# Splitting the top-k of a retrieval layer into three heads and five, with the row gathers begun 40 steps before the handover

**Profiler page.** How to read it: one execution, slowest core, us unless ns; L and a number is a source line. 1 busy time by engine, 2 the same in 40 slices (tenths; PEclk the granted TensorE clock), 3 DMA queues, 4 the chain that set the end, 5 groups by cost and what they waited for, 6 DMA issues and landing times.

```text
span 4128.0 us, 40543 instructions
## 1 busy us (share of the span) xinstructions
PE 3185.5 (77%) x12304; PEld 2295.9 (56%) x12304; DVE 2990.9 (72%) x7826; ACT 950.5 (23%) x2281; POOL 2276.1 (55%) x2063
## 2 busy tenths in 40 slices
PE   7999983688888876898888777899887784665556
PEld 6777772567767542777766443677765441222222
DVE  1222138988876799988876899877877799666766
ACT  3333110333331211433321111333321111000000
POOL 0000002666655666666755667666655667777776
PEclk9999996899999988999999988999998998787788
DMA  3222334899999999999989999999999999999999
GB/s 139 85 84 85 133 122 162 323 349 370 362 349 404 360 367 336 401 364 368 372 334 412 353 362 346 377 371 360 362 354 393 341 329 338 392 409 408 383 407 359
DMA packets 338825, 1333.79 MB, mean 323 GB/s; under 512 B 37936, under 2 KB 42416, under 8 KB 309936
## 3 DMA queue, kind: packets, MB, share of 16 engines
q0 software_dynamic: 294912, 1073.87, 68.7%
q1 hardware_dynamic: 42400, 252.61, 15.6%
q10 hardware_dynamic: 1296, 4.72, 0.3%
HBM read 1326.85 MB, written 4.19 MB: 322 GB/s over the span
## 4 chain that ended last, share of the span: by engine, by line
PE 40%; DVE 27%; POOL 12%; issue 8%; DMA 5%; DVEq 5%; ACT 2%; SPq 0%; ACTq 0%; POOLq 0%
PE main L405 19%; POOL rows L381 12%; DVE rows L1264 7%; PE main L413 7%; PE turn L468 5%; DMA rows<-ev,idx 5%; DVE acc L1287 4%; DVE late L1230 4%; PE main L581 2%; PE vbank L483 2%; DVEq L1176 2%; DVE tmi L1177 1%; DVE tmi L1182 1%; DVE merged L1180 1%; PE turn L514 1%
## 5 line engine op out<-in xcount | busy, mean ns | idle before, releaser
L381 POOL DMA_INDIRECT rows<-eu,idx x1024 | 1126.4, 1100 | 1185.7 <-DVE idx L1244 647.4
L381 POOL DMA_INDIRECT rows<-ev,idx x1024 | 1147.7, 1121 | 636.6 <-PE vbank L483 318.9
L1264 DVE CUSTOM_DVE_ANT_0 rows<-rows,hb 128x1024 f32<-128x1024 f32 x1024 | 1249.3, 1221 | 276.1 <-DMA rows<-eu,idx 259.8
L483 PE MATMUL vbank<-rows,vdiag 128*128 128x512 f32 x1664 | 971.4, 728 | 542.1 <-DMA rows<-ev,idx 365.6
L483 PEld LDWEIGHTS vbank<-rows,vdiag 128*128 128x128 f32 x1664 | 360.0, 230 | 1073.3 <-issue 801.6
L1287 DVE SCALAR_TENSOR_TENSOR acc<-rows,hact,acc 128x1024 f32<-128x1024 f32 x608 | 781.3, 1285 | 115.0 <-DMA rows<-ev,idx 100.2
L405 PE MATMUL main<-xT,ring 128*128 128x256 f32 x3584 | 805.5, 386 | 72.9 <-ACT mm L781 69.1
L405 PEld LDWEIGHTS main<-xT,ring 128*128 128x128 f32 x3584 | 695.8, 195 | 173.7 <-issue 70.5
L749 ACT ACTIVATE vdiag<-ident,hact 128x128 f32<-128x128 f32 x416 | 140.2, 391 | 531.5 <-DVE hact L1271 513.0
L581 PE MATMUL main<-late,ring 128*128 128x256 f32 x1024 | 225.9, 382 | 15.9 <-issue 15.9
L468 PE MATMUL turn<-craw_ln,cdiag 128*128 128x256 f32 x1024 | 231.7, 378 | 0.0
(11 more groups left out here) (186 smaller groups left out, 2632.6 us busy)
## 6 DMA issues: line engine op xcount, KB each, us to landing
ring<-wblocks SPq DMA_DIRECT2D x224, 1024.0 KB, 8.0
rows<-eu,idx POOLq DMA_INDIRECT x1024, 6.6
rows<-ev,idx POOLq DMA_INDIRECT x1024, 6.6
xT<-xt SPq DMA_DIRECT2D x4, 1024.0 KB, 16.9
pw<-poolw SPq DMA_DIRECT2D x16, 256.0 KB, 7.8
zy<-x SPq DMA_DIRECT2D x4, 1024.0 KB, 12.8
h_out<-acc ACTq DMA_DIRECT2D x8, 512.0 KB, 7.8
craw_ln<-ln1g SPq DMA_DIRECT2D x4, 512.0 KB, 15.2
```

Source lines behind the costliest of these rows:

```text
L381: pool.indirect_dma_start(rows[r][:, :], None, (eu, ev)[table], bass.IndirectOffsetOnAxis(ap=idx[c % 2][:, u, k:k + 1], axis=0)).then_inc( ...
L483: last = pe.matmul(vbank[half][:, :], vdiag[:, n % DIAGS, :], rows[r][:, half * 512:(half + 1) * 512], start=first, stop=False, skip_group ...
L1264: dve.tensor_tensor_reduce(r, r, hb[c % 2][:, t, :], 1.0, 0.0, ALU.mult, ALU.add, hdot[:, g % 2, k:k + 1]).then_inc(row_free, 1)
```

**Timings so far.**

| | before |
|---|---|
| median of 3 runs | 4131.28 us (4126.53 to 4136.75) |
| the profiled execution, its own time | 4129.77 us |
| its span in the trace | 4128.0 us |
| mean granted TensorE clock | 0.885 |
| TensorE busy | 3185.5 us (77%) |
| VectorE busy | 2990.9 us (72%) |
| GpSimd busy | 2276.1 us (55%) |
| ScalarE busy | 950.5 us (23%) |
| gathers of rows, bytes | 1073.87 MB in 294912 packets, 68.7% of the DMA engines' span |
| loads of weights and x, bytes | 252.61 MB, 15.6% |

**Computes.**

```python
def peer(x, w_q, sub_keys, expert_u, expert_v):
    b, l, d = x.shape
    t = b * l                                    # 1024 tokens, d = 1024
    xt = x.reshape(t, d)
    q = (xt @ w_q).reshape(t, PEER_HEADS, 2, PEER_HALF)
    s = jnp.einsum('thkc,knc->thkn', q, sub_keys)
    top_s, top_i = lax.top_k(s, PEER_TOPK)       # 16 of 128, both sides
    cand_s = top_s[:, :, 0, :, None] + top_s[:, :, 1, None, :]
    cand_i = top_i[:, :, 0, :, None] * PEER_KEYS + top_i[:, :, 1, None, :]
    best_s, best_pos = lax.top_k(cand_s.reshape(t, PEER_HEADS, 256), PEER_TOPK)
    expert_idx = jnp.take_along_axis(cand_i.reshape(t, PEER_HEADS, 256), best_pos, axis=-1)
    gate = jax.nn.softmax(best_s, axis=-1)
    # for each token: 128 rows of expert_u and 128 rows of expert_v
    h = jnp.einsum('td,thkd->thk', xt, expert_u[expert_idx])
    act = jax.nn.gelu(h, approximate=False) * gate
    return jnp.einsum('thk,thkd->td', act, expert_v[expert_idx])
```

**Patch.** The two rounds of a superchunk take heads 0 to 2 and heads 3 to 7. `EARLY` goes from 24 to 40, so a superchunk's second round ends at its row step 40. In the first superchunk the second round is woven into steps 0 to 40. TensorE and ScalarE compute query and scores of a head in turn, at other steps than before; the small tiles of the top-k hold ten (head, tile) pairs instead of eight.

```diff
-EARLY = 24
+EARLY = 40
+ROUNDS = ((0, 3), (3, 8))
+MOST = 10
...
-                if table == 0 and k == 0 and u in (0, 4):
-                    pool.wait_ge(idx_ready, c * 2 + u // 4 + 1)
+                if table == 0 and k == 0 and u in (0, 3):
+                    pool.wait_ge(idx_ready, c * 2 + u // 3 + 1)
...
 (TensorE, phase D)
-                query(0, 0)
-                until(o + 2)
-                query(0, 1)
-                until(o + 4)
-                if c + 1 < NC:
-                    dt_sums(c + 1)
-                score(0, 0)
...
+                for h in range(PH):
+                    until(o + (0, 4, 8, 16, 22, 37, 41, 45)[h])
+                    query(h)
+                    until(o + (2, 6, 10, 18, 24, 39, 43, 47)[h])
+                    score(h)
+                    if h == 0 and c + 1 < NC:
+                        dt_sums(c + 1)
...
 (ScalarE, phase D)
+                for h in range(PH):
+                    until(o + (2, 6, 10, 18, 24, 39, 43, 47)[h])
+                    query(h)
+                    until(o + (3, 7, 11, 19, 25, 40, 44, 48)[h])
+                    score(h)
+                    if h == 0 and c + 1 < NC:
+                        until(o + 5)
+                        front_dt(c + 1, 2)
+                    if h == 3:
+                        until(o + 22)
+                        exps(0)
+                until(o + 64)
                 exps(1)
...
 (VectorE)
-                weave(o + PD, front_d(c, 0), 40)
-                weave(o + 2 * PD, front_d(c, 1), 40)
+                weave(o + 34, front_d(c, 0), 31)
+                if c == 0:
+                    until(step(1, 0) - EARLY)
+                weave(o + 2 * PD, front_d(c, 1), 49)
```

More of the change, by code:

```diff
@@ L186, in build @@
         snext = late[:, 2848:2848 + KEYS]
[L187 to L192, removed]
-        mflat = merged[:, :, :].rearrange("p k t -> p (k t)")
[L194 to L199, removed]
+        bm, posf, self_, bex = (late[:, 2976 + a * 160:2976 + (a + 1) * 160].rearrange("p (u k) -> p u k", u=MOST) for a in range(4))
+        bsum = late[:, 3616:3616 + MOST]
+        cnext = late[:, 3632:3632 + NCAND]
+        mflat = merged[:, :, :].rearrange("p k t -> p (k t)")
+        tm = mflat[:, 0:320].rearrange("p (u s k) -> p u s k", u=MOST, s=2)
+        tf = mflat[:, 320:640].rearrange("p (u s k) -> p u s k", u=MOST, s=2)
+        cand = mflat[:, 640:640 + MOST * NCAND].rearrange("p (u n) -> p u n", u=MOST)
+        candi = mflat[:, 1140:1140 + MOST * NCAND].rearrange("p (u n) -> p u n", u=MOST)
+        tmi = sb("tmi", [P, MOST, 2, TOPK], U32)
+        pos = sb("pos", [P, MOST, TOPK], U32)
         hb = [sb(f"hb{b}", [P, NT, D]) for b in range(2)]
@@ L608, in front_d, with query, score @@
             def front_d(c):
-                def query(i, hh):
-                    w = block_in(c, (BA + BC + BW) // RING + i, hh)
-                    dst_ = bank(c, AJ * MA + MC + MW + i * 4, hh)
+                def query(h):
+                    w = block_in(c, (BA + BC + BW) // RING, h)
+                    dst_ = bank(c, AJ * MA + MC + MW, h)
                     channels(dst_, w, hT).then_inc(block_done, 1)
-                def score(i, hh):
-                    emptied(pe, c, AJ * MA + MC + MW + i * 4 + hh + 1)
-                    dst_ = turn_bank(c, AJ * TA + TW + i * 4, hh)
+                def score(h):
+                    emptied(pe, c, AJ * MA + MC + MW + h + 1)
+                    dst_ = turn_bank(c, AJ * TA + TW, h)
                     for t in range(NT):
@@ L620, in score @@
                             n = t * 2 + side
-                            last = pe.matmul(dst_[:, n * KEYS:(n + 1) * KEYS], qT[:, hh % 2, side, t * P:(t + 1) * P],
+                            last = pe.matmul(dst_[:, n * KEYS:(n + 1) * KEYS], qT[:, h % 2, side, t * P:(t + 1) * P],
                                              subk[:, side, :], start=True, stop=True)
@@ L627, in front_d @@
                 unturned(pe, c, AJ * TA + TW)
-                query(0, 0)
-                until(o + 2)
-                query(0, 1)
-                until(o + 4)
-                if c + 1 < NC:
-                    dt_sums(c + 1)
-                score(0, 0)
[L635 to L645, removed]
-                    until(o + p)
[L647 to L664, removed]
+                for h in range(PH):
[5 more added lines that the diff above has]
+                        dt_sums(c + 1)
+                    if h in (2, 4):
+                        until(o + (0, 0, 13, 0, 28)[h])
+                    if h == 4:
+                        until(o + 32)
+                for p in range(50, 2 * PD + 1, 3):
+                    until(o + p)
             pe.sem_inc(block_done, RING)
@@ L893, in front_d, with query, score @@
             def front_d(c):
[L894 to L901, removed]
+                def query(h):
+                    src = filled(c, BA + BC + BW + h + 1, h)[:, :].rearrange("p (a t) -> p a t", a=2)
+                    act.copy(qT[:, h % 2, :, :], src).then_inc(main_free, 1)
+                def score(h):
+                    src = turned(c, AJ * TA + TW, h)[:, :].rearrange("p (a n) -> p a n", a=4)
+                    act.wait_ge(topk_done, c * PH + h + 1)
+                    act.copy(ssb[:, h % 2, :, :], src).then_inc(turn_free, 1)
                 def exps(i):
                     act.wait_ge(sm_in, c * 2 + i + 1)
-                    act.activation(bex, bex, ACT.Exp).then_inc(sm_exp, 1)
+                    a, b = ROUNDS[i]
+                    act.activation(bex[:, 0:2 * (b - a), :], bex[:, 0:2 * (b - a), :], ACT.Exp).then_inc(sm_exp, 1)
                 o = step(c, ATD)
@@ L1167, in side_topk @@
             def side_topk(c, i, hh):
-                unturned(dve, c, AJ * TA + TW + i * 4 + hh + 1)
+                h = ROUNDS[i][0] + hh
+                unturned(dve, c, AJ * TA + TW + h + 1)
                 dve.memset(bsum, 0.0)
@@ L1173, in side_topk @@
                         u = hh * 2 + t
-                        s = ssb[:, hh % 2, t * 2 + side, :]
+                        s = ssb[:, h % 2, t * 2 + side, :]
                         dve.max(tm[:, u, side, 0:8], s)
@@ L1184, in side_topk, with candidates @@
                 last.then_inc(topk_done, 1)
-            def candidates():
+            def candidates(i):
+                n_u = 2 * (ROUNDS[i][1] - ROUNDS[i][0])
+                us = slice(0, n_u)
                 dve.drain()
-                dve.tensor_copy(tf, tmi[:, :, :, :])
+                dve.tensor_copy(tf[:, us, :, :], tmi[:, us, :, :])
                 dve.drain()
-                dve.tensor_scalar(tf[:, :, 0, :], tf[:, :, 0, :], float(KEYS), None, ALU.mult)
+                dve.tensor_scalar(tf[:, us, 0, :], tf[:, us, 0, :], float(KEYS), None, ALU.mult)
                 dve.drain()
-                for src, dst_ in ((tm, cand), (tf, candi)):
+                for src, dst_ in ((tm[:, us, :, :], cand[:, us, :]), (tf[:, us, :, :], candi[:, us, :])):
                     at = 0
@@ L1197, in candidates @@
                         dve.tensor_tensor(dst_[:, :, at:at + n], src[:, :, 1, 0:n],
-                                          src[:, :, 0, a:a + 1].to_broadcast([P, 8, n]), ALU.add)
+                                          src[:, :, 0, a:a + 1].to_broadcast([P, n_u, n]), ALU.add)
                         at += n
@@ L1201, in candidates @@
                         dve.tensor_tensor(dst_[:, :, at:at + 2], src[:, :, 1, 0:2],
-                                          src[:, :, 0, a:a + 1].to_broadcast([P, 8, 2]), ALU.add)
+                                          src[:, :, 0, a:a + 1].to_broadcast([P, n_u, 2]), ALU.add)
                         at += 2
                     dve.tensor_tensor(dst_[:, :, at:at + 8], src[:, :, 0, 8:16],
-                                      src[:, :, 1, 0:1].to_broadcast([P, 8, 8]), ALU.add)
+                                      src[:, :, 1, 0:1].to_broadcast([P, n_u, 8]), ALU.add)
                     yield
                 dve.drain()
-                for u in range(8):
+                for u in range(n_u):
                     s = cand[:, u, :]
@@ L1220, in candidates @@
                 dve.drain()
-                dve.tensor_copy(posf, pos[:, :, :])
-                dve.tensor_tensor(bex, bm, bm[:, :, 0:1].to_broadcast([P, 8, TOPK]), ALU.subtract).then_inc(sm_in, 1)
+                dve.tensor_copy(posf[:, us, :], pos[:, us, :])
+                dve.tensor_tensor(bex[:, us, :], bm[:, us, :], bm[:, us, 0:1].to_broadcast([P, n_u, TOPK]), ALU.subtract
+                                  ).then_inc(sm_in, 1)
                 dve.drain()
@@ L1226, in choose @@
             def choose(c, i):
-                for u in range(8):
+                h, n_h = ROUNDS[i][0], ROUNDS[i][1] - ROUNDS[i][0]
+                us = slice(0, 2 * n_h)
+                for u in range(2 * n_h):
                     for k in range(TOPK):
@@ L1237, in choose @@
                 dve.wait_ge(sm_exp, c * 2 + i + 1)
```

(12 more changed lines are left out.)

**Estimate beforehand.** The prediction took the DMA engines to bound the kernel once gathers run, except in the first superchunk's VectorE-bound second round. First front +32, superchunk 1 +4 and tail -42 made -6 us: 4122 us, range 4098 to 4142.

**Effect.** About level: a run takes 0.43% more time than it did.

The change made the kernel slower: 4148.37 us median (4126.05 to 4178.88, 26 runs) against 4130.81 us (4124.06 to 4148.56, 26 runs), a ratio of 1.0043 with a 95% interval of 1.0028 to 1.0057, or 17.6 us. The execution profiled after the change took 4157.31 us by its own time, with a span of 4155.6 us.

A forecast was written before the change was run, and what follows sets the result against it.

The forecast's parts named there:

- the later superchunks should keep their pace: Superchunks after the first: no slowdown, since indices still come before a gather can be issued; only superchunk 1 loses about 4 us.
- nine of the 27 sums: First front and start of superchunk 1: some sums cost 4 us, losing four dots-only steps about 4 us.
- The first front: First superchunk: with five more heads and 40 dots added, its front ends near 789 us, 32 us later.
- The few sums there: First superchunk's front: some sums add 4 us, beside 86 us for five heads and 52 us for 40 dots.
- First indices: First superchunk: top-k starts near 587 us and three heads, at 17.3 us each, have indices near 643 us.
- the wait for the first rows: First superchunk, after three heads have indices: VectorE waits about 7 us for the first gathered rows.
- The tail: After the last indices: 16 fewer DMA-bound steps, each 2.65 us at 397 GB/s, save 42 us.
- The rival named for a slower end: Phase D of the three later superchunks: gathers stall 8 us each, ending near 4149 us; chance of slower overall 0.18.
- a few us more: Later superchunks: queries four steps apart crowd TensorE less, which may gain a few us, not counted in the sum.

**Why the prediction was wrong.**

The forecast was 4122 us, 0.2% faster, within 4098 to 4142; the kernel took 4148.37 us, 0.4% slower.

**The main cause of the measured outcome.** The change moved VectorE's work out of the tail, where VectorE is busy about two thirds of the time, into the part with a front, above all into the last 42 steps of the top-k before a superchunk begins. There VectorE has no time left: it was busy 122.3 of 129.6 us before and 138.6 of 146.5 us after, and in all six kernels profiled it sat idle for only 7 to 8 us of this stretch, whatever its work. More was moved than the row work of 16 steps. Gathers and sums are tied by a constant distance of 28 steps, so shifting the start by 16 steps slid the ends of tiles (last sums, the layer norm that finishes a tile, the start of the next) into that stretch, and seven rows per tile end are barred from TensorE. VectorE got 27 more sums (1.285 us each, 35 us) and one more tile end (7 us) in the part with a front. Where one tile end of each superchunk had stood, VectorE's work fell by about 7 us in 28 steps and the time by 1 us on the average of three superchunks, as VectorE then waited for ScalarE.

With the distance lengthened to 44 steps, so that tile ends and sums return to their old places and the earlier start, the split and the order stay, the kernel took 4116.68 us, 0.3% less than before (ratio 0.9970, 0.9952 to 0.9989; the kernel after has 1.0043). So the 27 sums and the moved tile ends alone are worth 0.7%, about 30 us. With only the number of sums restored it took 4127.80 us (0.9987, 0.9966 to 1.0008). With 15 sums moved to VectorE in the old kernel's top-k stretch, it took 4154.89 us (1.0054, 1.0033 to 1.0075). The change is thus two that pull apart: the split and the new order alone, with the shift undone, gave 0.4% (0.9957), and the shift with its tile ends took 0.9% back.

**The step that failed** was "the later superchunks should keep their pace", with its ground that the DMA engines bound the kernel once gathers run. Superchunks 1 to 3 were given 4 us of growth in all; they grew by 21.4, 6.1 and 0.9 us, 28 us. The forecast counted nine of the 27 sums, five in the first front and four at the start of superchunk 1, at 8 us; the other 18, six in each superchunk, and the tile end it put at nothing. A DMA share of 0.95 was read as a bound. But in the last 42 steps before a handover VectorE was busy 122.3 of 129.6 us, and when its work there grew to 138.6 us the stretch grew to 146.5 us while the DMA share fell to 0.89. The share adds up the time that packets took, and does not go with the bytes in step: 0.95 went with 353 GB/s, and 1.01 with 397 GB/s in the tail. The HBM Reference of the Trainium skill, section "Specifications (TRN2)", puts a core's share at about 358 GB/s when both cores of a pair stream, and says that a core alone measures well above that. The tail's 397 GB/s on a lone core agrees. By that measured rate, the 358 GB/s of the late superchunks was no ceiling of the core.

**What was not looked at** is the second half of the step count. The forecast followed the gathers and the indices and took it that, but for those nine, sums stay with the engine and at the place that they had; the rule that keeps tile ends off TensorE stands in the function that assigns rows to engines, and its stages are counted from the shifted constant.

**The first front** was forecast 32 us later; it was 26.0 us later (758.3 to 784.3 us). The mechanism was right: 40 dots and five heads of top-k on an engine that was busy 129.6 of 144.3 us. The few sums there, put at 4 us, were worth 6.6 us: without them, in the kernel with the distance of 44 steps, the front ended at 777.7 us. First indices came at 639.8 us against a forecast 643 (the forecast's own start at 587 us with three heads at 17.3 us makes 639; its 4 us more had no reason), and the wait for the first rows was 5.4 us against 7. Earlier gathers are worth nothing as such there: with the shift undone and the early start kept, the first dot ran at 647.6 us instead of 691.8 us and the front ended at 760.6 us instead of 758.3 us.

**The tail** was forecast to give back 42 us. The one profiled pair shows 26.8 us, but profiled tails with the same steps differ: three with 260 steps of the same work took 654.8, 669.3 and 663.5 us, two with 244 steps 628.0 and 610.6 us. (The kernel with the distance of 44 steps lies between in gathers, 476 beside 492 and 460, and in time, 639.7 us.) The means, 662.5 and 619.3 us, differ by 43 us; single pairs differ by 27 to 59 us. The 628.0 us tail moved 388 GB/s where the 610.6 us one moved 398. So this term held on the average, as far as five tails can tell. With the part that has a front it makes 54.4 - 43 = +11 us, beside a median of +17.6 us with an interval of about 12 to 24 us; the rest is not explained.

**The rival named for a slower end** was stalls of 8 us in each of three superchunks, because query and score follow each other closely and the second indices come eight steps before use. It gave 4149 us, next to the 4148.37 us measured, and that is a coincidence. GpSimd waited for indices only once in the kernel after, ahead of its first gather. With split, order and the eight steps all kept and the distance of 44 steps, the kernel took 4116.68 us. With split and order kept and the shift undone, it took 4119.62 us (0.9957, 0.9930 to 0.9983), and its superchunks were 8 to 12 us shorter than before. VectorE's waits for the decay sums of the next superchunk, which TensorE makes between its queries, fell from 37.4 us in all to 14.2 us, which is as large as most of the gain in superchunks 1 and 2, but none of the 8.0 us in superchunk 3, where there are no such sums. The forecast named spaced queries as a source of "a few us more"; the gain is larger. In the kernel after, the waits for decay sums are short too (16.4 us in all), hidden under the added sums.

**What to carry to other kernels.**

Work that moves in a software pipeline drags along everything at a fixed distance from it: before shifting a constant, list which engine each item falls to in its new stage, ends of tiles included, not only when its data arrive. Price a stage by the engine whose idle time in it is small and stays so when its work changes (here 7 to 8 us in the last 42 steps, in six kernels), not by the highest busy share; DMA engines can be 95% occupied in a stage that another engine sets. Keep such a stage short: work put into one where the engine has no time left costs nearly its full time (6.1 us for five sums of 1.28 us), and work taken from one where it waits for others gives almost nothing back (1 us for 7 us). Starting transfers sooner pays only where the engine that uses them has time left.

**What the runs showed of the hardware that was not expected.**

A sum of 128 rows on VectorE takes 1.28 us, and moving five of them from TensorE lengthened a stretch in which VectorE was 94% busy by 6.1 us: the last 6% of idle time absorbed next to nothing (7.3 us of it before, 7.2 us with the five sums more). The `VectorE: DVE Perf Modes` page of the Trainium skill, section "The TRN2 errata — SBUF-src ops pay a fixed extra latency per instruction", gives (N + 151) / 0.96 ns for an fp32 add of two tensors; for N = 1024 that makes an estimate of 1224 ns. The tile end's addition of the layer norm's bias measured 1225 ns, and the multiplication by its weights 1226 ns.

The rate of the row gathers in the tail, where the DMA share is 1.00 or 1.01, is not the same from one execution to the next. The profiled tails moved 397, 388, 390, 398, 392 and 393 GB/s (before, after, shift undone, sums restored, 15 sums moved, distance of 44 steps), and their lengths differ by up to 17 us for the same work. What sets the rate stays open.
